# Shared keys and queries in another order: compression between query sets, norms of both token tiles per set, first scores ahead of the compressed keys

## What was changed

Query set 0 is projected as before; the compression now follows it, ahead of query sets 1 and 2, and the weight stream has its sets in that order. Between the two token tiles of query set 1 TensorE turns the hidden values and both kinds of keys. Norms and rotation of the queries are done per set, for both token tiles in one instruction each, with the squares on ScalarE; those of the keys likewise per token tile. ScalarE copies out the turned keys and queries instead of VectorE. The scores of the first unit of the sparse attention and its maxima and exponentials come ahead of the compressed keys, the compressed scores and their mask. The diff, cut to its core:

```diff
-                        ("bq", BQ_SETS), ("cmp", CMP_SETS), ("bout", OUT_SETS), ("cffn2", DENSE_SETS)):
+                        ("bq", 1), ("cmp", CMP_SETS), ("bq2", BQ_SETS - 1), ("bout", OUT_SETS), ("cffn2", DENSE_SETS)):
...
+        at["bq"] = [at["bq"]] + list(range(at["bq2"], at["bq2"] + BQ_SETS - 1))
...
-                for i in range(BQ_SETS):
-                    n = at["bq"] + i
-                    landed(pe, n)
-                    tok_product(n, 0, COLS if i < 2 else 256, ym_t)
-                for t in range(NT):
-                    b = take()
-                    for k in range(KD):
-                        last = mm(b[:, 0:48], ym_t[:, k, t * P:(t + 1) * P], col("b_wg", k * 48, 48),
-                                  start=(k == 0), stop=(k == KD - 1))
-                    filled(last)
+                def queries(i, between=None):
+                    landed(pe, at["bq"][i])
+                    tok_product(at["bq"][i], 0, COLS if i < 2 else 256, ym_t, between)
+                queries(0)
...
-                g.wait("bq_ready")
-                for u in range(NH // 4):
+                def hidden_turns():
+                    g.wait("cmp_out")
                     b = take()
-                    for i in range(2):
-                        for t in range(NT):
-                            r = 2 * u + i
-                            last = nc.tensor.transpose(b[:, (2 * i + t) * P:(2 * i + t + 1) * P],
-                                                       qkv[:, t, 2048 + r * P:2048 + (r + 1) * P], ident[:, :])
+                    for j in range(4):
+                        last = nc.tensor.transpose(b[:, 32 * j:32 * j + 31], cmp_t[:, j * P:(j + 1) * P],
+                                                   ident[0:31, 0:31])
                     filled(last)
-                g.wait("cmp_out")
-                b = take()
-                for j in range(4):
-                    last = nc.tensor.transpose(b[:, 32 * j:32 * j + 31], cmp_t[:, j * P:(j + 1) * P],
-                                               ident[0:31, 0:31])
-                filled(last)
+                    for kind in range(2):
+                        b = take("act")
+                        for gg in range(GRP):
+                            for t in range(NT):
+                                last = nc.tensor.transpose(b[:, (gg * NT + t) * P:(gg * NT + t + 1) * P],
+                                                           kdup[:, t, kind, gg, :], ident[:, :])
+                        filled(last)
+                queries(1, hidden_turns)
+                queries(2)
+                for t in range(NT):
+                    b = take()
+                    for k in range(KD):
+                        last = mm(b[:, 0:48], ym_t[:, k, t * P:(t + 1) * P], col("b_wg", k * 48, 48),
+                                  start=(k == 0), stop=(k == KD - 1))
+                    filled(last)
                 g.wait("gelu_ready")
                 for which in range(2):
...
-                all_out()
-                b = take()
...
+                vc_out = made["dve"]
+                g.wait("bq_ready")
+                for u in range(NH // 4):
+                    b = take("act")
+                    for i in range(2):
+                        for t in range(NT):
+                            r = 2 * u + i
+                            last = nc.tensor.transpose(b[:, (2 * i + t) * P:(2 * i + t + 1) * P],
+                                                       qkv[:, t, 2048 + r * P:2048 + (r + 1) * P], ident[:, :])
+                    filled(last)
+                def late_keys():
+                    pe.wait_ge(sems("evacuated"), vc_out)
+                    b = take()
+                    filled(mm(b[:, 0:GRP * HD], spread_c[0:NCMP, :], vcf, start=True, stop=True))
+                    g.wait("keys_ready")
...
-            def sparse():
-                all_out()
...
+                pe.wait_ge(sems("evacuated_act"), made["act"])
+                scores(0)
+                late_keys()
+                all_out()
+                cmp_scores()
                 for u in range(len(UNITS) + 3):
-                    if u < len(UNITS):
+                    if 0 < u < len(UNITS):
...
+                def queries_out(s, ts=range(NT)):
                     w = COLS if s < 2 else 256
+                    for t in ts:
+                        out_of(v.tensor_copy(qkv[:, t, 2048 + s * COLS:2048 + s * COLS + w], full()[:, 0:w]))
+                    if NT - 1 in ts:
+                        g.done(v.tensor_copy(pev, ones1), "kv_in")
+                def query_stats(s):
+                    nh = 6 if s < 2 else 4
+                    g.wait("ssq_ready")
+                    g.done(v.tensor_reduce(ssq[:, 0:2 * nh], scr[:, 0:2 * nh * HD].rearrange("p (n v) -> p n v", v=HD),
+                                           AX, ALU.add))
+                def rope_both(x1, x2, shape, sin, cos):
+                    n = 8 * shape[1] * shape[2]
+                    tm = [rtmp[:, i * n:(i + 1) * n].rearrange("p (a h j) -> p a h j", a=shape[1], j=8) for i in range(4)]
+                    for dst, aa, bb in ((0, x1, cos), (1, x2, sin), (2, x2, cos), (3, x1, sin)):
+                        g.done(v.tensor_tensor(tm[dst], aa, bb, ALU.mult))
+                    g.done(v.tensor_tensor(x1, tm[0], tm[1], ALU.subtract))
+                    g.done(v.tensor_tensor(x2, tm[2], tm[3], ALU.add))
+                def query_norms(s):
+                    nh = 6 if s < 2 else 4
+                    shape = [P, NT, nh, HD]
+                    rstd_of(P, 2 * nh, 1.0 / HD)
+                    c0 = 2048 + s * COLS
+                    q4 = qkv[:, :, c0:c0 + nh * HD].rearrange("p a (h v) -> p a h v", v=HD)
+                    r4 = rstd[:, 0:2 * nh].rearrange("p (a h) -> p a h", a=NT).unsqueeze(3).to_broadcast(shape)
+                    g.done(v.tensor_tensor(q4, q4, r4, ALU.mult))
+                    g.done(v.tensor_tensor(q4, q4, row("bq_g").unsqueeze(1).unsqueeze(1).to_broadcast(shape), ALU.mult))
+                    sin, cos = (csn[:, c:c + 16].rearrange("p (a j) -> p a j", a=NT).unsqueeze(2)
+                                .to_broadcast([P, NT, nh, 8]) for c in (0, 24))
+                    rope_both(q4[:, :, :, 0:8], q4[:, :, :, 8:16], shape, sin, cos)
...
+                def key_norms():
...
+                    g.done(v.tensor_reduce(ssq[:, 0:8], scr[:, 0:512].rearrange("p (n v) -> p n v", v=HD), AX, ALU.add))
+                    rstd_of(P, 8, 1.0 / HD)
+                    shape = [P, 2, GRP, HD]
...
+                g.done(v.tensor_scalar(row("bq_g"), row("bq_g"), HD ** -0.5, None, ALU.mult))
+                key_norms()
                 queries_out(0)
...
-                    g.done(v.tensor_tensor(scr[:, t * D:(t + 1) * D], qkv[:, t, 2048:3072], qkv[:, t, 2048:3072],
-                                           ALU.mult))
-                g.done(v.tensor_reduce(ssq[:, 0:32], scr[:, 0:2048].rearrange("p (n v) -> p n v", v=HD), AX, ALU.add))
-                rstd_of(P, 32, 1.0 / HD)
-                g.done(v.tensor_scalar(row("bq_g"), row("bq_g"), HD ** -0.5, None, ALU.mult))
-                for t in range(NT):
-                    q3 = qkv[:, t, 2048:3072].rearrange("p (h v) -> p h v", v=HD)
-                    head_norm(q3, q3, P, NH, t * NH, row("bq_g"), None)
-                    rope(q3, P, NH, t)
-                g.done(v.tensor_copy(pev, ones1), "bq_ready")
                 for which in range(2):
-                    bk = full_by_set(at["cmp"] + CMP_SETS - 1) if which else full()
-                    out_of(v.tensor_copy(cmp_t[:, which * CMP_H:(which + 1) * CMP_H], bk[0:31, 0:CMP_H]))
+                    out_of(v.tensor_copy(cmp_t[:, which * CMP_H:(which + 1) * CMP_H], full()[0:31, 0:CMP_H]))
                 g.done(v.tensor_copy(pev, ones1), "cmp_out")
...
-                    out_of(v.tensor_copy(q2[:, 2 * u:2 * u + 2, :], full()[:, :].rearrange("p (k t) -> p k t", k=2)))
+                query_stats(0)
+                query_norms(0)
                 g.done(v.tensor_copy(spread_c.rearrange("p (h n) -> p h n", h=NCH),
                                      ident[0:16, 0:16].unsqueeze(1).to_broadcast([16, NCH, 16])))
                 g.done(v.memset(pc, 0.0))
+                queries_out(1, (0,))
                 bk = full()
...
                 g.done(v.tensor_tensor(hid2, hid, hid, ALU.mult))
                 g.done(v.tensor_scalar(hid2, hid2, 0.044715, 1.0, ALU.mult, ALU.add))
-                g.done(v.tensor_tensor(hid2, hid2, hid, ALU.mult), "gelu_in")
+                g.done(v.tensor_tensor(hid2, hid2, hid, ALU.mult), "kv_in")
+                queries_out(1, (1,))
                 g.wait("tanh_ready")
                 g.done(v.scalar_tensor_tensor(out=hid2, in0=hid2, scalar=1.0, in1=hid, op0=ALU.add, op1=ALU.mult))
                 g.done(v.tensor_scalar(hid, hid2, 0.5, None, ALU.mult), "gelu_ready")
+                query_stats(1)
+                query_norms(1)
```

(163 more changed lines are left out.)

9 lines of the change are left out of this document (2 added, 7 removed).

## What the kernel has to compute

```python
def shared_kv(h, positions, kv_norm, kv_w, kc_pe, vc_pe, kc_w1, kc_w2, vc_w1, vc_w2, kc_gain, ks_gain, kw_gain):
    hn = rms_norm_2(h, kv_norm)
    parts = (hn @ kv_w).reshape(B, T, 6, N_KV_GROUPS, HEAD_DIM_2)
    kc_raw, vc_raw = parts[:, :, 0], parts[:, :, 1]
    ks, vs = parts[:, :, 2], parts[:, :, 3]
    kw, vw = parts[:, :, 4], parts[:, :, 5]
...
    def compress(raw, pe, w1, w2):
        blk = raw[:, idx] + pe[None, None, :, None, :]
        blk = jnp.moveaxis(blk, 3, 2).reshape(B, n_cmp, N_KV_GROUPS, CMP_LEN * HEAD_DIM_2)
        return jax.nn.gelu(blk @ w1) @ w2
...
    kc = partial_rope(rms_norm_2(kc, kc_gain), positions[:, ends])
    ks = partial_rope(rms_norm_2(ks, ks_gain), positions)
    kw = partial_rope(rms_norm_2(kw, kw_gain), positions)
...
# native_sparse_attention
    proj = xn @ w_in
    q = partial_rope(rms_norm_2(proj[..., :HD].reshape(B, T, N_HEADS, dh), q_gain), positions)
    gates = jax.nn.sigmoid((proj[..., HD:] + b_gate).astype(jnp.float32)).reshape(B, T, 3, G, HG)
...
        o = g[:, :, 0] * o_c + g[:, :, 1] * o_s + g[:, :, 2] * o_w   # compressed, selected, window
```

## Baseline

| | before |
|---|---|
| median of 3 runs | 2422.94 us (2419.42 to 2427.64) |
| the profiled execution, its own time | 2422.25 us |
| its span | 2420.5 us |
| PE busy | 2287.9 us (95%) |
| DVE busy | 681.0 us (28%) |
| ACT busy | 328.9 us (14%) |

### One profiled run, no edit

One profiled execution on the slowest core, in us unless ns is written; L12 is line 12 of the kernel. 1 busy time (PEld: TensorE's weight loads), 2 busy tenths in 40 slices (PEclk: granted clock), 3 DMA queues, 4 the chain that ended last, 5 costly groups with the idle time before them and its releaser, 6 DMA issues.

```text
span 2420.5 us, 31662 instructions
## 1 busy us (share of the span) xinstructions
PE 2287.9 (95%) x13420; PEld 1531.2 (63%) x13420; DVE 681.0 (28%) x1413; ACT 328.9 (14%) x851; POOL 10.0 (0%) x36
## 2 busy tenths in 40 slices
PE   4999999999799999999999999999899999589999
PEld 3676777676666666766445554456577766457776
DVE  5662133353310010001100111235321225652212
ACT  2211000221100000000000000112211120331111
POOL 0000000000000000000000000000000000000000
PEclk9989999999799999999999999999999999699999
DMA  9743577420599979997999899922134434104440
GB/s 399 287 183 120 207 302 302 187 79 1 235 426 397 384 307 376 378 387 288 411 422 425 348 422 426 401 105 105 79 131 157 156 130 168 42 1 159 155 156 18
DMA packets 55408, 584.28 MB, mean 241 GB/s; under 512 B 6256, under 2 KB 6640, under 8 KB 8432
## 3 DMA queue, kind: packets, MB, share of 16 engines
q1 hardware_dynamic: 53424, 577.73, 59.3%
q10 hardware_dynamic: 1856, 4.68, 0.5%
HBM read 581.34 MB, written 1.05 MB: 241 GB/s over the span
## 4 chain that ended last, share of the span: by engine, by line
PE 89%; DVE 8%; ACT 1%; issue 1%; DMA 1%; DVEq 0%; SPq 0%; ACTq 0%
PE bank L839 19%; PE bank L1029 10%; PE bank L853 9%; PE bank L965 8%; PE bank L650 6%; PE bank L672 5%; PE bank L976 4%; PE bank L992 4%; PE bank L1048 4%; PE bank L811 4%; PE bank L1059 2%; PE bank L1009 2%; PE bank L954 1%; PE bank L1083 1%; PE bank L633 1%
## 5 line engine op out<-in xcount | busy, mean ns | idle before, releaser
L839 PE MATMUL bank<-h_t,ring 128*128 128x256 f32 x2112 | 468.1, 380 | 2.5 <-DVE h_t L1522 1.6
L839 PEld LDWEIGHTS bank<-h_t,ring 128*128 128x128 f32 x2112 | 403.1, 191 | 82.8 <-issue 28.7
L853 PE MATMUL bank<-ring,proj 128*128 128x512 f32 x528 | 240.3, 599 | 0.2
L1029 PE MATMUL bank<-ring,scr 128*32 128x256 f32 (+1 forms) x2448 | 226.1, 381 | 0.0
L1029 PEld LDWEIGHTS bank<-ring,scr 128*32 128x32 f32 (+1 forms) x2448 | 131.2, 121 | 85.2 <-issue 24.1
L965 PEld LDWEIGHTS bank<-scr,ring 128*128 128x128 f32 x1408 | 160.6, 192 | 26.0 <-issue 26.0
L1777 DVE SCALAR_TENSOR_TENSOR proj<-bank,cols,proj 128x254 f32<-128x254 f32 (+1 forms) x176 | 76.9, 478 | 347.0 <-ACT proj L2592 342.4
L965 PE MATMUL bank<-scr,ring 128*128 128x128 f32 x1408 | 166.5, 277 | 2.4 <-issue 2.4
L853 PEld LDWEIGHTS bank<-ring,proj 128*128 128x128 f32 x528 | 101.4, 193 | 101.7 <-issue 96.8
L650 PE MATMUL bank<-ring,h_t 128*128 128x384 f32 (+1 forms) x448 | 139.4, 472 | 0.2 <-DVE scr L2089 0.2
L672 PE MATMUL bank<-h_t,ring 128*128 128x256 f32 x576 | 130.4, 388 | 3.0 <-DVE proj L1617 3.0
(11 more groups left out here) (457 smaller groups left out, 2209.8 us busy)
## 6 DMA issues: line engine op xcount, KB each, us to landing
ring<-in_stream SPq DMA_DIRECT2D x317, 1536.0 KB, 8.9
scr<-in_stream SPq DMA_DIRECT2D x25, 1536.0 KB, 11.8
proj<-in_stream SPq DMA_DIRECT2D x24, 1536.0 KB, 10.9
gate<-in_b_ada ACTq DMA_DIRECT2D x3, 512.0 KB, 10.3
x<-in_x ACTq DMA_DIRECT2D x1, 1024.0 KB, 11.8
out<-x SPq DMA_DIRECT2D x4, 256.0 KB, 2.0
cols<-in_cols SPq DMA_DIRECT2D x1, 965.5 KB, 6.1
ws<-in_sgu_w ACTq DMA_DIRECT2D x2, 256.0 KB, 10.6
```

The source lines that it names most:

```text
L839: last = mm(b[:, u * T:(u + 1) * T], w[:, u, k, :], h_t[:, k, :], start=(k == 0), stop=(k == KD - 1))
L853: last = mm(bank[4 + 2 * t + hh][:, :], actb[:, j % 4, t * P:(t + 1) * P], slot(n)[:, 2 * KD * P + hh * 512:2 * KD * P + (hh + 1) * 512], ...
L1029: last = mm(bank[i % 3][row_:row_ + width, 0:2 * P].rearrange("p (u f) -> p u f", u=2), hg[:, k, lo:lo + width], w[s_][:, :, k, :], start= ...
```

## Timing with the edit

The edit hardly moved the run time (-0.38%).

| | before | changed |
|---|---|---|
| median of 20 runs | 2418.36 us (2410.82 to 2427.69) | 2406.92 us (2402.16 to 2421.89) |
| ratio, 95% interval | | 0.9962 (0.9946 to 0.9979) |
| the profiled execution, its own time | 2422.25 us | 2405.39 us |
| its span | 2420.5 us | 2403.6 us |
| stretch from the first product of query set 0 to the first product of the output projection | 144.23 us | 135.37 us |

The ratio is worth 9.2 us, with an interval of 5.1 to 13.1; the medians lie 11.4 us apart, inside it. The two profiled executions lie 16.9 us apart, but 8.0 us of this is there before the change begins: query set 0 starts at 2010.80 in one and 2002.79 in the other. It is 8.86 us shorter; behind it the two traces are alike (265.5 and 265.4 us to the end of the span).

A forecast was written before the change was run, and what follows sets the result against it. The prediction took VectorE's serial chain, with TensorE idle behind it, to bound the stretch. Compressed scores starting 5.2 us earlier plus 2.1 us saved behind them gave 7.3 us less, 2415.6 us, range 2410.0 to 2421.0.

The forecast's parts named there:

- TensorE waits for VectorE there, and the change takes the norms under the products.: Before the compressed scores: TensorE idles 1.6, 7.7 and 6.4 us behind VectorE's serial chain; most of it moves under the products.
- A wait of under 1 us for a bank that VectorE empties late.: During the products: TensorE waits under 1 us for a bank that VectorE empties only after the norms of set 0.
- The products and the moved turns end 49.2 us behind query set 0.: They end near 2060: the same work as before, 1.6 us of turns and under 1 us of bank wait.
- 6.8 us behind the gates for the table loads of sigmoid and root and the last norm.: Behind the gates: two ScalarE table loads of 1.3 us each, a reduction and norms over 512 elements, estimated at 6.8 us.
- 2.0 us of query turns and 2.5 of copies.: After the last norms: TensorE turns the queries in 2.0 us, then ScalarE copies them out in 2.5 us.
- 1.9 us of first scores, 3.2 of compressed keys.: Ahead of the compressed scores: estimates of 1.9 us for first scores and 3.2 us for the compressed keys following them.
- 2.1 us saved behind the compressed scores because the first unit's maxima are done.: Behind the compressed scores: unit 0's mask and reduction, 2.5 us, are already done; waiting for the exponential gives back 0.4 us.
- The strongest way to the other side, a tail longer by more than 8 us through table loads and bank waits.: Two table loads, bank waits and ScalarE's ordered copies stretch the new tail over 8 us, whole 2424 us; no own chance.
- Up to 3 us more if the compressed scores run at a higher clock.: At the compressed scores: shorter TensorE gaps could allow a higher clock and save up to 3 us more.
- 7.3 us in all.: Sum of the saving: compressed scores start 5.2 us earlier, plus 2.1 us behind them; units then run as before, VectorE-paced.
- 2415.6 us, between 2410.0 and 2421.0.: Whole kernel: 0.3% less; chance 0.52 faster by over 0.3%, 0.43 within 0.3%, 0.05 slower by over 0.3%.

## Review

### Why the direction and the mechanism were right, and the time lay outside the range

The main cause: VectorE's norms of query sets 0 and 1, 3.7 us each, run under the compression and the later query products, so that only set 2's norm stands between the last product and the turns of the queries. With these two norms alone put back behind the gates, the stretch from the first product of query set 0 to the output projection took 142.5 us; it is 135.4 in the changed kernel and 144.2 in the kernel before. That is 7.1 of the 8.9 us, and timed that kernel's ratio to the one before was 0.9994 (0.9976 to 1.0012).

The hidden norms and the new order belong together. In the kernel before, the compression covered the norms of all queries (a chain of 16.4 us on VectorE, for which TensorE waited only 1.6 us), and what TensorE waited long for were the hidden values, 7.7 us, and the compressed keys, 6.4 us, which VectorE reached only behind the norms. The new order takes the hidden values' part under query sets 1 and 2, but takes the compression away from the norms. With all of the change but the two hidden norms TensorE waited 13.7 us for the norms, and the compressed scores started 71.25 us behind the first product of query set 0, against 70.95 in the kernel before; with the two norms hidden as well they start at 63.87. How much of this the moved hidden values and the ScalarE copies of the keys are worth each was not tried alone.

What failed in the forecast is the level that it started from, 2422.9 us where twenty executions gave 2418.4, and in its sum the term for the products, 49.2 us where 48.1 were measured.

Step by step:

- *TensorE waits for VectorE there, and the change takes the norms under the products.* Right. TensorE's waits of 1.6, 7.7 and 6.4 us ahead of the compressed scores became one of 1.1, one of 6.2 and one of 1.9.
- *A wait of under 1 us for a bank that VectorE empties late.* Right but for a little: 1.09 us, in query set 1, for a copy that VectorE makes only behind set 0's norm.
- *The products and the moved turns end 49.2 us behind query set 0.* They ended at 48.1. This is the main term of the sum that was mis-sized. It was built on the kernel before, whose compression took 15.56 us in that one execution, its first 8 us at a mean granted clock of 0.80; it took 14.00 in a second execution of the same kernel and in the one execution of each of the six other kernels. In the kernel before this loss is off the path, since TensorE then waits for VectorE anyway (1.55 us, and 3.10 in the faster case, with the stretch at 144.2 and 144.6 us). The change puts the compression on the path, so taking 15.56 over from the old trace made the new path 1.6 us too long; the bank wait and small gaps took up 0.5 of it. That a slow compression would cost its 1.6 us there is inferred, since none occurred. The Trainium skill ("TensorE: Matmul & The Clock Gate", Part 1) says that one and the same kernel runs a different number of matmuls at the lower clock at its start from run to run; here two executions of one kernel differ in the same way far behind the start.
- *6.8 us behind the gates for the table loads of sigmoid and root and the last norm.* 7.2 measured, with 2.35 us of it VectorE's wait for ScalarE.
- *2.0 us of query turns and 2.5 of copies.* The turns took 3.7 us at a granted clock of 0.50, and the copies ran beside them with 0.7 us left over: 4.4 together beside 4.5 forecast, which is luck, since two errors cancel.
- *1.9 us of first scores, 3.2 of compressed keys.* 1.1 and 3.1. The first scores ran at a granted clock of 1.00; in the kernel before, the scores of two units took 3.8 us at 0.50, 1.9 us for each, and the forecast held that time.
- *2.1 us saved behind the compressed scores because the first unit's maxima are done.* 1.8 measured, but it doesn't speak for the early first scores: with first scores, maxima and exponentials back in their old order the stretch took 134.9 us, half a microsecond less. They delay the compressed scores by 1.7 us. In the one execution of it there is, this part of the change is worth nothing.
- *The strongest way to the other side, a tail longer by more than 8 us through table loads and bank waits.* It did not come: the table loads were in the sum, and the bank wait is 1.1 us.
- *Up to 3 us more if the compressed scores run at a higher clock.* It did not come: they took 7.0 us at a granted clock of 0.50 in both kernels.
- *7.3 us in all.* The stretch shows 8.9, the ratio 9.2 (5.1 to 13.1). The 1.6 us between forecast and trace are the two terms above, 1.1 for the products and 0.8 for the first scores, less 0.3 for the rest.
- *2415.6 us, between 2410.0 and 2421.0.* The time was 2406.92, 8.7 us less. Here the step that failed was the level, more than the difference. The forecast stood on 2422.94 us, the median of three runs, and twenty runs of the same kernel gave 2418.36. That is 4.6 us, and taken from there 7.3 us less would have been 2411.1. Another 1.6 us are the terms above. The last 2.5 us are the medians lying further apart (11.4 us) than the stretch in the two traces (8.9), and their cause is open; the spread of executions is wide enough for it. Runs of the kernel before lie between 2410.8 and 2427.7, those of the changed one between 2402.2 and 2421.9, 11 of 20 below 2407.

Where that spread comes from is seen in part. The slowest of the twenty executions of the changed kernel had a mean granted clock of 0.965, the fastest 0.975. Each row is the window from 60 to 300 us, ahead of any changed code, in the kernel before and then in the changed one (us, busy time of PE, PEld, DVE, ACT and POOL, PEclk, DMA share, GB/s):

```profile
60.00:300.00 240.00, 229.85 (x1245) 167.68 (x1244) 99.75 (x154) 34.86 (x70) 3.08 (x3) 0.93 0.52 197
```
```profile
60.00:300.00 240.00, 228.47 (x1273) 166.73 (x1272) 103.40 (x156) 35.62 (x71) 3.08 (x3) 0.97 0.53 205
```

The granted clock was 0.93 in one execution and 0.97 in the other; from 300 to 1900 us it was alike. By the start of query set 0 the two were 8.0 us apart. That is no work of the change, which begins only there; two executions of the kernel before lay 4.2 us apart at the same place (2010.8 and 2015.0). So a single pair of executions would have shown 16.9 us for a change that is worth about 9. What decides the clock of an execution so early was not tried.

Open remains the worth of the copies that ScalarE took over. With them on VectorE again the compressed scores started 1.7 us later, but the units behind ran shorter by as much, in the one execution there is. Of that, 1.0 us lies at the very end, where the granted clock was 1.00 instead of 0.79; the kernel before, in which VectorE copies too, did not have it in either of its two executions.

### What to carry to other kernels

Where one engine waits at the end of a stage for a serial chain of another, cut the chain by pieces of input and put each piece under the products of the next; what counts is the work left behind the last product. Moving a large product away also takes away what it covered: here the new order paid only because the norms found other cover. A small product late in the stage is cover too: the gates' 3.7 us, moved ahead of the compression, lengthened the stretch by 3.0 us. Before adding up a new path, look at which rows of the old trace were off the path: their clock and their waits may be one execution's own, and they start to count when the path moves onto them. And when the forecast difference is smaller than the spread of executions, take the stretch between two anchors of the traces for the difference, and widen the range for the level.

### What was not expected of the hardware

- A table load of ScalarE takes 1.28 us and the activation behind it starts 0.01 to 0.02 us later. Two loads with a sigmoid between them took 2.9 us in all.
- The same compression of 64 matmul instructions took 15.56 us in one execution of a kernel and 14.00 in another, and the stage around it took 144.2 and 144.6 us.
- The same sixteen turns took 1.93 us behind no wait and 1.97 us behind a wait of 1.55 us, both at a granted clock of 1.00, but 3.46 us at 0.55 behind a wait of 3.10 us, and 3.68 us at 0.50 behind one of 6.24 us.
